# Recurrent layer: merged 512-column products, alternating bank pairs, and the down unit ahead of the gate unit

**Profile.** One profiled execution on the slowest core, in us unless ns is written; L12 is line 12 of the kernel. 1 busy time (PEld: TensorE's weight loads), 2 busy tenths in 40 slices (PEclk: granted clock), 3 DMA queues, 4 the chain that ended last, 5 costly groups with the idle time before them and its releaser, 6 DMA issues.

```text
span 858.9 us, 13361 instructions
## 1 busy us (share of the span) xinstructions
PE 848.2 (99%) x4881; PEld 746.5 (87%) x4881; DVE 677.2 (79%) x970; ACT 542.2 (63%) x746; POOL 38.3 (4%) x57
## 2 busy tenths in 40 slices
PE   8999999999999999999999999999999999999997
PEld 8988789888888888889888888889999898888886
DVE  6899668887877798868887886787987877776764
ACT  5855656757556566576666656578988764555533
POOL 1000100000000041000000000000010100000000
PEclk9999999999999999999999999999999999999999
DMA  7544534665654344224666655435364046545511
GB/s 277 202 169 180 196 141 152 235 235 205 214 211 166 144 179 165 99 99 152 240 216 242 227 202 209 152 130 214 135 243 164 0 149 245 214 182 215 220 50 50
DMA packets 22909, 152.82 MB, mean 178 GB/s; under 512 B 2608, under 2 KB 2736, under 8 KB 5712
## 3 DMA queue, kind: packets, MB, share of 16 engines
q1 hardware_dynamic: 22176, 149.45, 47.8%
q0 software_dynamic: 544, 2.49, 0.9%
q10 hardware_dynamic: 144, 0.26, 0.1%
HBM read 151.14 MB, written 1.05 MB: 177 GB/s over the span
## 4 chain that ended last, share of the span: by engine, by line
PE 84%; DVE 6%; DMA 2%; ACT 2%; issue 1%; POOL 0%; SPq 0%; ACTq 0%; DVEq 0%
PE ring L1799 36%; PE acc L1863 25%; PE ring L1848 9%; PE ring L1810 3%; PE acc L2085 3%; DVE w_lo L1005 2%; DMA raw<-in_stream_dram 2%; PE ring L1829 1%; PE ring L2067 1%; PE ring L2243 1%; PE acc L1757 1%; PE ring L2125 1%; PE ring L2145 0%; PE acc L1883 0%; DVE la L1212 0%
## 5 line engine op out<-in xcount | busy, mean ns | idle before, releaser
L1005 DVE TENSOR_TENSOR w_lo<-raw,w_hi 128x2048 fp32r<-128x2048 f32 (+1 forms) x145 | 318.1, 2198 | 5.5 <-ACT w_hi L511 5.5
L511 ACT ACTIVATE w_hi<-raw 128x2048 fp32r<-128x2048 f32 (+1 forms) x146 | 266.9, 1840 | 54.6 <-DMA raw<-in_stream_dram 51.4
L1799 PE MATMUL ring<-hh,w_hi 128*128 128x512 f32 x944 | 223.9, 390 | 0.0
L1799 PEld LDWEIGHTS ring<-hh,w_hi 128*128 128x128 f32 x944 | 175.3, 188 | 35.1
L1799 PEld LDWEIGHTS ring<-hh,w_lo 128*128 128x128 f32 x944 | 117.4, 192 | 2.7 <-DVE usum L1123 0.3
L1799 PE MATMUL ring<-hh,w_lo 128*128 128x256 f32 x944 | 118.4, 283 | 0.1
L1863 PE MATMUL acc<-w_hi,a_hi 128*128 128x512 f32 x264 | 103.6, 393 | 0.2
L1863 PE MATMUL acc<-w_lo,a_hi 128*128 128x512 f32 x264 | 102.8, 389 | 0.0
L1863 PE MATMUL acc<-w_hi,a_lo 128*128 128x512 f32 x264 | 102.8, 389 | 0.0
L1123 DVE TENSOR_TENSOR usum<-ring,usum 128x512 f32<-128x512 f32 x65 | 44.8, 689 | 55.0 <-ACT usum L516 55.0
L1848 PE MATMUL ring<-hh,w_hi 128*128 128x256 f32 x480 | 87.8, 285 | 0.0
(11 more groups left out here) (247 smaller groups left out, 961.8 us busy)
## 6 DMA issues: line engine op xcount, KB each, us to landing
raw<-in_stream_dram SPq DMA_DIRECT2D x134, 1024.0 KB, 4.8
raw<-in_stream_dram SPq DMA_DIRECT2D x12, 512.0 KB, 3.8
gatew<-in_gatew_dram POOLq DMA_DIRECT2D x4, 384.0 KB, 4.0
x<-in_x_dram SPq DMA_DIRECT2D x2, 512.0 KB, 3.8
out_dram<-xn SPq DMA_DIRECT2D x3, 256.0 KB, 2.6
row<-in_row_dram POOLq DMA_DIRECT2D x1, 640.0 KB, 4.8
gup_raw<-in_gup_dram SPq DMA_DIRECT2D x3, 128.0 KB, 10.8
par<-in_par_dram SPq DMA_DIRECT2D x1, 274.0 KB, 4.6
```

Of the source, the lines that this page charges most:

```text
L511: nc.scalar.activation(w_hi[:, u % RING, 0:n], raw[:, u % RAW, 0:n], ACT.Copy).then_inc(hi_split, 1)
L1005: nc.vector.tensor_tensor(w_lo[:, u % RING, 0:n], raw[:, u % RAW, 0:n], w_hi[:, u % RING, 0:n].bitcast(f32), ALU.subtract).then_inc(lo_spl ...
L1799: last = nc.tensor.matmul(into, w_parts[part][:, u % RING, lo:lo + P], moving(kc), start=(n, kc) == (0, 0), stop=(n, kc) == (1, KC - 1), s ...
```

**Timings so far.**

| what | value |
|---|---|
| time, median of 3 runs | 861.55 us (861.0 to 861.8) |
| profiled execution | 860.65 us, span 858.9 us |
| TensorE (PE) busy | 848.2 us, 99% |
| VectorE (DVE) busy | 677.2 us, 79% |
| ScalarE (ACT) busy | 542.2 us, 63% |
| mean granted TensorE clock | 0.999 |

**Reference program.**

```python
def recurrent_mixer(h, w_in, conv_w, conv_b, gate_w, gate_b, lam, w_out):
    u = jnp.einsum('bsd,dc->bsc', h, w_in)
    gate, xb = u[..., :WIDTH], u[..., WIDTH:]
    xb = causal_depthwise_conv(xb, conv_w, conv_b)
    y = rg_lru(xb, gate_w, gate_b, lam)
    return jnp.einsum('bsc,cd->bsd', y * jax.nn.silu(gate), w_out)

def rg_lru(u, gate_w, gate_b, lam):
...
    g = jnp.einsum('bshi,hio->bsho', uh, gate_w) + gate_b
    g = jax.nn.sigmoid(g.astype(jnp.float32))
...
    log_a = -LRU_C * r * jax.nn.softplus(-lam.astype(jnp.float32))
    a = jnp.exp(log_a)
    mult = jnp.sqrt(-jnp.expm1(2.0 * log_a))
    bterm = mult * (i * u.astype(jnp.float32))
...
    _, h = lax.associative_scan(combine, (a, bterm), axis=1)
```

**Change tried.** The x and g units of steps 1 to 4 become `merged` units: per weight tile one 512-column product of the high weights with both parts of the input, and one 256-column product of the low weights. Their output takes two banks, and a ScalarE copy with a VectorE sum joins the halves. x(j) and g(j) use the same pair of banks, the pair changes with each step, and the head products use the pair of their step's gate. In steps 2 to 4 the down unit stands ahead of the gate unit. The places of the gate's operations and of the splits on ScalarE and VectorE change too.

```diff
@@ -88,7 +88,8 @@
 
     units, u = {}, U_LRU
     for j in range(LRU_ITERS + 2):
-        for kind, e in (("x", j), ("g", j), ("d", j - 2)):
+        x, g, d = ("x", j), ("g", j), ("d", j - 2)
+        for kind, e in (x, d, g) if j < LRU_ITERS - 1 else (x, g, d):
             if 0 <= e < LRU_ITERS:
                 units[kind, e] = u
                 u += 1
@@ -117,7 +118,22 @@
 
 LRU_UNIT = lru_plan()
 
-BRANCH_BANK, GATE_BANK, HEAD_BANKS = 0, 2, (1, 3)
+LAST_BRANCH_BANK, LAST_GATE_BANK = 0, 1
+
+
+def branch_pair(j):
+
+    return 0 if j % 2 or j == 0 else 1
+
+
+def gate_pair(j):
+
+    return 0 if j % 2 else 1
+
+
+def head_bank(e, k):
+
+    return k + (2 if e % 2 == 0 or e == LRU_ITERS - 1 else 0)
 
 
 SCORE_BANKS = [GEN["kv"] % 4, (GEN["kv"] + 1) % 4]
@@ -815,11 +831,13 @@
             def branch_taken(j):
 
                 act.wait_ge(used, LRU_UNIT["x", j] + 1)
-                if j == 0:
-                    nc.scalar.activation(xb[:, :, :], ring[:, 0:2, S:2 * S], ACT.Copy).then_inc(branch_crossed, 1)
+                if j:
+                    act.wait_ge(conv_ready, j)
+                if j < LRU_ITERS - 1:
+                    b = 2 * branch_pair(j)
+                    nc.scalar.activation(xb[:, :, :], ring[:, b:b + 2, S:2 * S], ACT.Copy).then_inc(branch_crossed, 1)
                 else:
-                    act.wait_ge(conv_ready, j)
-                    nc.scalar.activation(xb[:, :, :], ring[:, BRANCH_BANK, :].rearrange("p (k s) -> p k s", k=2),
+                    nc.scalar.activation(xb[:, :, :], ring[:, LAST_BRANCH_BANK, :].rearrange("p (k s) -> p k s", k=2),
                                          ACT.Copy).then_inc(branch_free, 1)
 
             def gates(e):
@@ -830,7 +848,7 @@
                     act.wait_ge(filled, FULL["lru"] + 2 * e + k)
                     for r, buf in ((0, rg), (1, ig)):
                         c = 2 * (2 * e + k) + r
-                        last = nc.scalar.activation(buf[:, k, :], ring[:, HEAD_BANKS[k], r * S:(r + 1) * S],
+                        last = nc.scalar.activation(buf[:, k, :], ring[:, head_bank(e, k), r * S:(r + 1) * S],
                                                     ACT.Tanh, scale=0.5, bias=half_bias[:, c:c + 1])
                         own.mark(last) if r == 0 else last.then_inc(ri_ready, 1)
 
@@ -881,13 +899,17 @@
             def gated(j):
 
                 act.wait_ge(used, LRU_UNIT["g", j] + 1)
-                if j == 0:
-                    nc.scalar.activation(gg[:, 0, :, :], ring[:, 2:4, S:2 * S], ACT.Copy).then_inc(gate_crossed, 1)
-                    act.wait_ge(gate_summed, 1)
-                    gate = gg[:, 0, :, :]
+                if j < LRU_ITERS - 1:
+                    if j > 1:
+                        act.wait_ge(act_ready, STEP_LRU + j - 1)
+                    b = 2 * gate_pair(j)
+                    nc.scalar.activation(gg[:, j % 2, :, :], ring[:, b:b + 2, S:2 * S], ACT.Copy).then_inc(gate_crossed, 1)
+                    act.wait_ge(gate_summed, j + 1)
+                    gate = gg[:, j % 2, :, :]
                 else:
+                    gate = ring[:, LAST_GATE_BANK, :].rearrange("p (k s) -> p k s", k=2)
+                if j:
                     act.wait_ge(gate_free, j)
-                    gate = ring[:, GATE_BANK, :].rearrange("p (k s) -> p k s", k=2)
                 nc.scalar.activation(sgate[:, :, :], gate, ACT.Tanh, scale=0.5).then_inc(gate_ready, 1)
 
             def act_high(e):
@@ -903,21 +925,22 @@
                     gates(e)
                     tanhs(e)
                 lru_taps(j)
-                if j < 2:
+                if j == 0:
                     gated(j)
                 if j:
                     decays(e)
                     roots(e)
                 for u in plan[0]:
                     split(u)
-                if j >= 2:
+                if j == LRU_ITERS - 1:
                     gated(j)
-                for u in plan[1]:
-                    split(u)
-                if j == LRU_ITERS - 1:
                     last_gates(j)
                 elif j:
                     act_high(e)
+                for u in plan[1]:
+                    split(u)
+                if 0 < j < LRU_ITERS - 1:
+                    gated(j)
                 for u in plan[2]:
                     split(u)
 
@@ -1543,12 +1566,15 @@
                 nc.vector.scalar_tensor_tensor(out=iu[:, :, :], in0=ig[:, :, :], scalar=1.0, in1=xc[:, :, :],
                                                op0=ALU.add, op1=ALU.mult).then_inc(branch_used, 1)
 
+            def branch_summed(j):
+
+                b = 2 * branch_pair(j)
+                dve.wait_ge(branch_crossed, j + 1)
+                nc.vector.tensor_tensor(xb[:, :, :], ring[:, b:b + 2, 0:S], xb[:, :, :], ALU.add).then_inc(branch_free, 1)
+
             def lru_conv(j):
 
-                if j == 0:
-                    dve.wait_ge(branch_crossed, 1)
-                    nc.vector.tensor_tensor(xb[:, :, :], ring[:, 0:2, 0:S], xb[:, :, :], ALU.add).then_inc(branch_free, 1)
-                    dve.wait_ge(branch_free, 1)
+                dve.wait_ge(branch_free, j + 1)
                 dve.wait_ge(taps_ready, 2 * STEP_LRU + j + 1)
                 for back in (1, 2, 3):
                     for k in range(2):
@@ -1587,17 +1613,20 @@
                 dve.wait_ge(gate_free, e + 1)
                 nc.vector.tensor_tensor(actl[:, :, :], yy[:, :, :], gg[:, e % 2, :, :], ALU.mult).then_inc(act_ready, 1)
 
+            def lru_gate_summed(j):
+
+                b = 2 * gate_pair(j)
+                dve.wait_ge(gate_crossed, j + 1)
+                nc.vector.tensor_tensor(gg[:, j % 2, :, :], ring[:, b:b + 2, 0:S], gg[:, j % 2, :, :], ALU.add).then_inc(gate_summed, 1)
+
             def lru_gate(j):
 
-                if j == 0:
-                    dve.wait_ge(gate_crossed, 1)
-                    nc.vector.tensor_tensor(gg[:, 0, :, :], ring[:, 2:4, 0:S], gg[:, 0, :, :], ALU.add).then_inc(gate_summed, 1)
-                    dve.wait_ge(gate_summed, 1)
-                    gate = gg[:, 0, :, :]
+                if j < LRU_ITERS - 1:
+                    dve.wait_ge(gate_summed, j + 1)
+                    gate = gg[:, j % 2, :, :]
                 else:
-                    if j > 1:
-                        dve.wait_ge(act_ready, STEP_LRU + j - 1)
-                    gate = two(GATE_BANK)
+                    dve.wait_ge(act_ready, STEP_LRU + j - 1)
+                    gate = two(LAST_GATE_BANK)
                 dve.wait_ge(gate_ready, STEP_LRU + j + 1)
                 nc.vector.scalar_tensor_tensor(out=gg[:, j % 2, :, :], in0=sgate[:, :, :], scalar=1.0, in1=gate,
                                                op0=ALU.add, op1=ALU.mult).then_inc(gate_free, 1)
@@ -1610,10 +1639,13 @@
 
             for j in range(LRU_ITERS):
                 e, plan = j - 1, LRU_AHEAD[j]
+                if j < LRU_ITERS - 1:
+                    branch_summed(j)
                 if j:
                     inputs_gated(e)
                 lru_conv(j)
-                if j < 2:
+                if j == 0:
+                    lru_gate_summed(j)
                     lru_gate(j)
                 if j:
                     recurrence(e)
@@ -1624,14 +1656,17 @@
                     dve.wait_ge(used, LRU_UNIT["d", e - 2] + 1)
                     nc.vector.tensor_copy(a_hi[:, e % 2, :, :], actl[:, :, :]).then_inc(a_hi_ready, 1)
                     act_low(e)
-                if j >= 2:
                     lru_gate(j)
+                if 0 < j < LRU_ITERS - 1:
+                    act_low(e)
                 for u in plan[1]:
                     split(u)
                 if 0 < j < LRU_ITERS - 1:
-                    act_low(e)
+                    lru_gate_summed(j)
                 for u in plan[2]:
                     split(u)
+                if 0 < j < LRU_ITERS - 1:
+                    lru_gate(j)
 
             e = LRU_ITERS - 1
             inputs_gated(e)
@@ -1784,12 +1819,14 @@
                 elif kc % 2 == 0:
                     pe.wait_ge(h_lo_ready, lows + 4 * t + kc // 2 + 2)
 
-            def merged(u, k, i=0, done=None):
+            def merged(u, k, i=0, done=None, free=None, low_first=None):
 
                 ready(u, i)
                 if done is not None:
                     pe.wait_ge(summed, done)
-                order = (0, 1) if k == 0 else (1, 0)
+                if free is not None:
+                    pe.wait_ge(*free)
+                order = (1, 0) if (k == 1 if low_first is None else low_first) else (0, 1)
                 for n, part in enumerate(order):
                     for f in range(2):
                         into, moving = ((ring[:, 2 * k + f, :], lambda kc: hh[:, kc, :, :]),
@@ -2234,26 +2271,30 @@
             def gates(e):
 
                 pe.wait_ge(conv_ready, e + 1)
-                if e:
+                if e == LRU_ITERS - 1:
                     pe.wait_ge(ri_ready, 2 * e)
                 else:
```

(18 more changed lines are left out.)

**Forecast.** TensorE was taken to bound the recurrent layer; merging gives back 1.6 us, but stalls of 5.6 and 3.2 us and a 19.8 us ring leave a delay of 11 to 11.5 us: 872.5 us, range 867 to 877.

**Outcome.** New time over old: 1.0133, so slower.

The changed kernel takes 872.81 us (median of 5 runs, 871.52 to 873.94) against 861.55 us before: ratio 1.0133, 95% interval 1.0122 to 1.0143, or 11.3 us more. First its page: busy time by engine, and the chain that ended last as shares of the span.

A forecast was written before the change was run, and what follows sets the result against it.

The forecast's parts named there:

- What merging gives: Eight recurrent-layer units on TensorE: each merged unit takes 5.57 us instead of 5.76, giving back about 1.6 us.
- TensorE stalls 5.6 us ahead of the gate unit of step 1: TensorE ready at about 590.0 waits for the branch's sum, which VectorE ends near 595.7 after three weight splits.
- The head products of step 2 wait 3.2 us more: They wait for the sum of gate 1, ending at 610.0, where TensorE is ready at 606.8.
- a ring through both engines: Steps 2 to 4: gate copy, wait for its sum and third split take 19.8 us; TensorE's step would be 18.1.
- A delay of 11 to 11.5 us at the last convolution: Lateness built up by the recurrent layer's last convolution, on which the end of the layer hangs: 11 to 11.5 us.
- nothing given back: The layer after the recurrent one is bound by TensorE and returns none of the 11 to 11.5 us delay.

**Why the prediction was right.**

The forecast was 872.5 us, range 867 to 877, and slower with a chance of 0.90; measured were 872.81 us. The main cause of the 11.3 us: the two-bank outputs of the eight units need a copy on ScalarE and a sum on VectorE each, and these stand in the program order of the two engines behind splits of weights and behind each other. ScalarE and VectorE so became one chain of work from the splits of step 0 to the convolution of step 5, which ends the layer 9.6 us later; TensorE, which had set the pace, waits for it, 8.6 us in four places. For 6.1 of the 11.3 us order alone shows it: with the third split put ahead of the wait for the gate's sum the kernel took 869.54 us, and with the sums of step 1 moved forward as well 866.75 us, with every copy and sum still done. For the other 5.2 us no run shows it.

**What merging gives: 0.19 us a unit, 1.6 us in all.** The size was right: a unit went from 5.76 to 5.57 us (eight times 0.19 are 1.5). With the products narrow again and all else kept, the kernel took 872.74 us against 872.81: the gain was off the path. The Trainium skill's page "TensorE: Matmul & The Clock Gate", section "Wait — 56ns, not 53.3ns?", gives back-to-back matmuls a fixed cost of about 2.5 ns at full clock; by an estimate from this figure that is what a merged pair would save. Here 256 columns take 120 ns and 512 take 228, so a merged pair saves 2 x 120 - 228 = 12 ns; the trace does not agree with the smaller figure for this stream, in which each product has a weight load of its own, and the measurement decides.

**TensorE stalls 5.6 us ahead of the gate unit of step 1, as VectorE first does three splits.** Right: 5.35 us; VectorE's sum started at 595.57 behind the third split, though ScalarE's copy for it had ended at 592.99. The same page of the Trainium skill says under "Architectural detail: the array is 16× 32×32, not 1× 128×128" that ScalarE and VectorE are strict first in, first out, and the trace agrees.

**The head products of step 2 wait 3.2 us more.** This step missed: they waited 0.48 us. They depend on the sum of step 1's gate; the forecast had it end at 610.0, and TensorE ready at 606.8. In the trace the layer began 0.67 us later than before; counted from its start, the sum ended at 609.1, 0.9 us early, and TensorE was ready at 608.8, 2.0 us late. On TensorE's side a term was left out: during the 5.35 us of waiting the granted clock fell from 1.00 to 0.50, and the next 16 products took 5.39 us instead of 3.65, which is 1.74 of the 2.0 us. The slip did no harm to the total, since the head products depended on the sum and not on when TensorE was ready. For the same reason a stall of TensorE is not what its removal would give: with the branch of step 1 summed 4.4 us earlier the wait of 5.35 us shrank to 0.96, another grew from 0.48 to 6.96, and the kernel took 875.09 us, 2.3 us more and not less.

**Steps 2 to 4 close a ring through both engines, 19.8 us a step against TensorE's 18.1.** The mechanism was right, with the waits that were named (ScalarE 1.38 us for the gate's sum, VectorE 2.50 us for the split behind it). The size was a little high: 18.5, 19.7 and 19.5 us, 57.8 in all where three times 19.8 are 59.4. TensorE's 18.1 was a slip: two units a step at 0.19 us less make 18.3 of 18.7, and 18.31 was measured (628.31 to 646.62). With that split put ahead of the wait ScalarE's and VectorE's two waits and TensorE's last two (0.61 and 2.13 us) vanished: 869.54 us.

**A delay of 11 to 11.5 us at the last convolution, and nothing given back.** The size was somewhat off: the last convolution started 10.24 us later, of which 0.67 had been lost before the layer began, so the layer itself lost 9.6 us. The term that was too large is the delay of the two engines: their three steps came to 1.6 us less than forecast, and the sum of the gate ahead of them 0.9 us earlier. These 2.5 us are more than the 1.4 to 1.9 that the layer fell short by, so another part of the forecast delay, which it does not spell out, was too low. Behind its last head products 0.8 us were lost (194.17 us to the end, before 193.40), which the forecast had as nothing. The timed difference of 11.3 us came out near the forecast in part because the losses outside the layer stood in for what the layer lacked, and that part was luck. The 0.67 us ahead of the layer is not shown to belong to the change: its code there is the same, and the traces of the changed kernel and its four edited versions reach the layer's first head products at anything from 588.39 to 590.22 us, the kernel before at 588.67.

That loss behind the layer is seen in the next layer. TensorE waits there for a sum of VectorE, which it did not before, and ScalarE waits longer for weights. TensorE and ScalarE in the changed kernel, then ScalarE before:

```profile
727.94 2.17 PE L1836 MATMUL ring<-hh,w_lo 128*128 128x256 f32 x16 [0.81 <-DVE usum L1146]
...
723.70 1.91 ACT L527 ACTIVATE w_hi<-raw 128x2048 fp32r<-128x2048 f32 x1 [4.19 <-DMA raw<-in_stream_dram]
...
712.67 1.92 ACT L511 ACTIVATE w_hi<-raw 128x2048 fp32r<-128x2048 f32 x1 [3.62 <-DMA raw<-in_stream_dram]
```

The wait for the weights grew by 0.57 us, and VectorE's wait behind it, ahead of the sum that TensorE needs, by the same (from 2.84 to 3.41). The four edited versions of the changed kernel have TensorE's wait too (0.91, 0.71, 0.50 and 0.84 us). Why the weights came later is open. Open is also how the last 5.2 us (866.75 against 861.5) divide between the length of the copies and sums, the bank pair that the head products share with their gate, and the down unit's new place. In the kernel that took 866.75 us TensorE still waited 0.96 us ahead of the gate unit of step 1, 2.95 ahead of the first down unit and 0.54 ahead of the head products of step 3; no run took these apart.

**What to carry to other kernels.**

When a change shortens the engine that sets the pace but gives work to its helpers, walk through the helpers' program order step by step: 0.7 us of sum behind three splits cost a wait of 5.35 us, and one split a step, placed behind a wait, cost 3.3 us of the whole. Ask of each idle stretch what the released work itself waits for later; an earlier sum that only moves the wait gains nothing (875.09 us). An engine can be 78% busy over the span and still be, with a second one, the path: look at its share in the stage that is changed (VectorE 88%, ScalarE 90% of 44.5 us in the middle of this layer, before the change).

**What the runs showed of the hardware.**

The granted TensorE clock fell to 0.50 during the wait of 5.35 us in the changed kernel and during the wait of 6.96 us in the kernel with the branch of step 1 summed early, and the work that came first behind them ran at 0.50; in the kernel of 866.75 us it did not fall in a wait of 2.95 us or behind it (1.00 from 604 to 610). The same slow stretch costs differently by what stands in it: behind the wait of 5.35 us it lay in the gate unit, where TensorE had to wait for the sum of the gate anyway; behind the wait of 6.96 us it lay in the head products (3.75 us instead of 1.97), which ScalarE and VectorE needed, and VectorE waited 1.8 us longer (2.74 instead of 0.95).
